# Expert weights in transfers with runs of 8 KB, and the two expert products in that order

## The chip, the cores and the metric

The kernel runs on one core of one Trainium2 chip. The metric is the device time of one execution in microseconds (us); lower is better. The core has a matmul engine (TensorE; PE for its matmuls, PEld for its weight loads), VectorE (DVE), ScalarE (ACT), GpSimd (POOL), and a sync engine (SP) that issues all transfers from the chip's memory (HBM). The transfers themselves are carried out by 16 DMA engines that work side by side.

## What is computed

One layer over 256 latent tokens and 256 context tokens, width 1024, all in float32: a mixer (one wide projection, a convolution branch, a gated linear attention branch, output projections) and then a mixture of experts, top 4 of 32, on the 256 latent tokens. The change concerns the experts only:

```python
def _clamped_swiglu(hid):
    x_glu = jnp.minimum(hid[..., ::2], SWIGLU_LIMIT)
    x_lin = jnp.clip(hid[..., 1::2], -SWIGLU_LIMIT, SWIGLU_LIMIT)
    return x_glu * jax.nn.sigmoid(SWIGLU_ALPHA * x_glu) * (x_lin + 1.0)
...
    hid = h_pad[rows] @ w1[e] + b1[e]        # w1[e]: 1024 x 2048 (w_exp_in)
    y = _clamped_swiglu(hid) @ w2[e] + b2[e] # w2[e]: 1024 x 1024 (w_exp_out)
    return acc.at[rows].add(y * wts[:, None].astype(y.dtype)), None
```

Even columns of the hidden layer are the gate, odd ones the linear part. One expert has 8 MB of w_exp_in and 4 MB of w_exp_out.

## The kernel before

The mixer runs first, on weights streamed through three buffers of 2 MB (`ring`). After the router, the selected tokens are cut into **items**: one expert and up to 128 of its token slots. With the inputs at hand there are 31 items. An item with at most 64 tokens is narrow and has a block A of 64 slots; a wide one has blocks A and B.

The weights of one item fill 12 buffers `unit0` to `unit11` of 1 MB. Units 0 to 7 hold w_exp_in and 8 to 11 w_exp_out. The 12 units are also all there is: unit n of the next item may be loaded as soon as TensorE has used unit n of this one (`unit_used` counts them), so the transfers can be at most one item ahead. SP issues them in the order 0 to 11 in `item_weights` (L849 to L863). One unit is `[128 partitions, UK=2 tiles, UN=1024 columns]`: each partition gets two runs of 4 KB. For w_exp_in a unit is two row tiles of one half (a "pair") of the 2048 columns, so that units 0 to 3 are pair 0 and units 4 to 7 are pair 1.

For one item TensorE runs in this order (`item_pe`, L752):

- `product` for pair 0, then pair 1 (L714 to L725): the 64 slots of a block are the stationary operand, and half of the 1024 columns go to PSUM partitions 0 to 63, the other half to 64 to 127 of the same bank. A call `pe.matmul` in float32 shows in the trace as two instructions. ACT copies each pair to `hid` (L1182): pair 0 while pair 1 is being multiplied, pair 1 afterwards.
- `transpose_weigh` (L749), then `transpose_hid` (L741): eight 128x128 transposes per block. `hid` is the stationary operand, read with a step, since gate and linear columns alternate: m runs over every second column.
- `gather` (L680): the tokens of the next item are picked with a one-hot matrix; ACT copies them to `xs`.
- `scatter_block` (L591): the result of the item before is added to the output. A narrow item scatters here; a wide one scatters A of the item before ahead of its transposes.
- the out product (L725 with `hs`) on units 8 to 11, when DVE has finished the activation (`swiglu`, L1584 to L1596) into `hs`. ACT and DVE then split its result into `y_hi` (L1211) and `y_lo` (L1613), which signals `y_out`.

The bias `b_exp_in` is transposed once during the mixer (L447), with the same step, into an order of columns that matches `hs` (`hid_tile`).

Of the kernel before, what the change touches and what calls it, by code (L numbers as in the profile page):

```python
# [36 lines left out]
P = 128  # L37
# [18 lines left out]
def build(nc, x, c, ctx_tokens, c_ctx, w_ada, b_ada, g_mix_norm, w_in, w_dw, b_dw, g_conv_ln, b_conv_ln,  # L56
          w_conv_out, w_alpha, b_alpha, g_gla_norm, w_gla_out, w_out, g_ffn_norm, w_router, b_router,
          w_exp_in, b_exp_in, w_exp_out, b_exp_out, g_final, out, debug=None):

    _, SEQ, D = x.shape  # L60
    LCTX = ctx_tokens.shape[1]
    T = LCTX + SEQ
    KT = D // P
# [43 lines left out]
    late = ada(2) + ada(3) + ada(4) + ada(5)  # L107
# [6 lines left out]
    NSTREAM = len(stream)  # L114
    NRING = 3
    MOD_DVE = 5
    UK, UN = 2, 2 * NF
    UPP = KT // UK
    PAIRS = 2 * FF // UN
    UPI = UPP * (PAIRS + 1)  # L120
    JH = FF // P // 2


# [3 lines left out]
    def at(name, kb, shape, dt=F32):  # L127
        return nc.alloc_sbuf_tensor_at(name, list(shape), dt, offset=base + int(kb * KB))
# [19 lines left out]
    ident = small("ident", [P, P])  # L148
# [36 lines left out]
    b1_rows = at("b1_rows", 92, [E, 2 * FF])  # L185
# [35 lines left out]
    m = at("m", 152, [P, LAT_TT, D])  # L221
# [18 lines left out]
    blocks = rt("blocks", [P, ITEMS_OF_ONE, E])  # L240
# [5 lines left out]
    rankT = rt("rankT", [E, LAT_TT, P])  # L246
    probT = rt("probT", [E, LAT_TT, P])

    unit = [at(f"unit{n}", 8 * n if n < 6 else 100 + 8 * (n - 6), [P, UK, UN]) for n in range(UPI)]
    hid = at("hid", 164, [P, 2, PAIRS, NF])  # L250
    xs = at("xs", 172, [P, KT, SLOTS])
    hs = at("hs", 176, [P, 2, 2 * JH, HALF_P])
# [15 lines left out]
    with stack:  # L268
        def sem(name):
            return stack.enter_context(nc.semaphore(name))  # L270
# [24 lines left out]
            return [sem(name + "_a"), sem(name + "_b")]  # L295

        unit_landed = [sem(f"unit_landed{n}") for n in range(UPI)]
        unit_used, items_done = sem("unit_used"), sem("items_done")
        hid_out, ht_full, ht_out, y_out = both("hid_out"), both("hidT_full"), both("hidT_out"), both("y_out")
        glu_ok, sig_ok, hs_ok = both("glu_ok"), both("sig_ok"), both("hs_ok")  # L300
        xs_full, xs_out = sem("xs_full"), sem("xs_out")
# [28 lines left out]

            return eng.value_load(item_wide[0:1, bass.ds(i, 1)], min_val=0, max_val=1)

        def hid_tile(slot):


            g, half = divmod(slot, 2)
            return (NF // P) * (g // 2) + 2 * half + g % 2


        chunk_used = []  # L340
# [3 lines left out]
        def _(pe):  # L344
# [96 lines left out]
            b = d_open()  # L441
            for part in range(2):
                for slot in range(FF // P):
                    j = hid_tile(slot)
                    cols = b1_rows[:, j * 2 * P:(j + 1) * 2 * P].rearrange("e (m two) -> e two m", two=2)[:, part, :]
                    g = part * (FF // P) + slot
                    ins = pe.transpose(b[:, g * E:(g + 1) * E], cols, ident[0:E, 0:E])  # L447
            ins.then_inc(d_full, 1)
            pe.wait_ge(bias_in, 5 * 16)

# [260 lines left out]
            gather((1,), xs0_banks)  # L711
            pe.wait_ge(d_empty, nd[0])

            def product(i, n, blocks, dst, tokens_of, uses=True):  # L714

                for m in range(UPP):
                    w = unit[n * UPP + m]
                    pe.wait_ge(unit_landed[n * UPP + m], i * 16 + 32)  # L720
                    for kk in range(UK):
                        k = m * UK + kk
                        for blk in blocks:
                            for half in range(2):
                                ins = pe.matmul(dst[blk][half * HALF_P:(half + 1) * HALF_P, :], tokens_of(blk, k),  # L725
                                                w[:, kk, half * NF:(half + 1) * NF],
                                                start=(k == 0), stop=(k == KT - 1), skip_group_check=True)
                    if uses:
                        ins.then_inc(unit_used, 1)
                return ins  # L730

            def transpose_hid(i, blk):


                pe.wait_ge(hid_out[blk], i * 2 + 2)
                dst = bank[6:8] if blk == B else bank[4:6]
                for part in range(2):
                    for g in range(JH):
                        pair, jj = divmod(g, 2)
                        cols = hid[:, blk, pair, jj * 2 * P:(jj + 1) * 2 * P].rearrange("s (m two) -> s two m", two=2)[:, part, :]  # L740
                        ins = pe.transpose(dst[part][:, g * P:(g + 1) * P], cols, ident[:, :])  # L741
                    ins.then_inc(ht_full[blk], 1)

# [8 lines left out]
            def item_pe(i, blocks):  # L752

                wide = B in blocks

                pe.wait_ge(xs_out, i * 2 + 2)
                if wide:
                    pe.wait_ge(sc_out, i + 1)
                for n in range(PAIRS):
                    if wide and n == 1:  # L760
                        pe.wait_ge(y_out[A], i + 1)
                    product(i, n, blocks, {A: bank[4 + n], B: bank[6 + n]},
                            lambda blk, k: xs[:, k, blk * HALF_P:(blk + 1) * HALF_P])
# [23 lines left out]
                place = {hid_tile(slot): slot for slot in range(FF // P)}  # L787
                hs_of = lambda blk, k: hs[:, blk, place[k], :]
                if wide:
                    pe.wait_ge(hs_ok[B], i + 1)  # L790
                    product(i, PAIRS, [B], {B: bank[5]}, hs_of, uses=False).then_inc(yb_full, 1)
                pe.wait_ge(xs_out, i * 2 + 3)
                pe.wait_ge(hs_ok[A], i + 1)
                product(i, PAIRS, [A], {A: bank[7]}, hs_of)
# [26 lines left out]
        def _(sp):  # L821
# [26 lines left out]

            def item_weights(e, refill=None, again=False, order=range(UPI), ready={}):  # L849


                w1 = w_exp_in[0][bass.ds(e, 1)].rearrange("a (t p) n -> (a p) t n", p=P)
                w2 = w_exp_out[0][bass.ds(e, 1)].rearrange("a (t p) n -> (a p) t n", p=P)
                for n in order:
                    pair, m = divmod(n, UPP)
                    src = w1[:, m * UK:(m + 1) * UK, pair * UN:(pair + 1) * UN] if pair < PAIRS else w2[:, m * UK:(m + 1) * UK, :]
                    if refill is not None:
                        sp.wait_ge(unit_used, refill * UPI + (n + 1 - UPI))
                    if again:
                        sp.wait_ge(unit_landed[n], 16)  # L860
                    for gate in ready.get(n, ()):
                        sp.wait_ge(*gate)
                    sp.dma_start(unit[n][:, :, :], src).then_inc(unit_landed[n], 16)  # L863


            slot_free = lambda n: [chunk_used[max(c for c in range(NSTREAM) if c % NRING == n // 2)]]
# [136 lines left out]
        def _(act):  # L1003
# [172 lines left out]
            def item_act(i, blocks):  # L1176

                wide = B in blocks
                for n in range(PAIRS):
                    act.wait_ge(unit_used, i * UPI + (n + 1) * UPP)  # L1180
                    for blk in blocks:
                        act.activation(hid[:, blk, n, :], bank[(6 if blk == B else 4) + n][:, :], ACT.Copy).then_inc(hid_out[blk], 1)  # L1182
                if not wide:
                    take_weights(i, bank[6])
                for blk in blocks:
                    act.wait_ge(glu_ok[blk], i + 1)
                    act.activation(sig[:, blk, :, :], swi[:, blk, 0, :, :], ACT.Sigmoid, scale=ALPHA).then_inc(sig_ok[blk], 1)  # L1187
# [495 lines left out]
```

## Time and profile before

| | |
|---|---|
| median of 3 runs | 1447.25 us (1446.67 to 1447.67) |
| the profiled execution | 1445.85 us |
| its span in the trace | 1444.1 us |
| TensorE matmuls busy | 1370.3 us, 95% of the span |
| DVE / ACT busy | 31% / 24% |
| DMA queue 1 busy | 81.2% of 16 engines' span |
| bytes moved | 465.93 MB, mean 323 GB/s |

The span is what the trace covers; the execution's own time is 1.75 us longer. The mixer and the router take the first 473 us, the experts the next 950 us, the final norm and the store the rest. Busy time of TensorE counts matmuls that are pipelined, so 95% doesn't by itself say what waits for what.

### The profile page before, as it was taken

What the parts mean: (1) busy time and instruction counts of PE and PEld (TensorE: products, weight loads), DVE (VectorE), ACT (ScalarE), POOL (GpSimd) and SP (SyncE); (2) the same over time, 40 slices, a digit from 0 to 9 for tenths busy, and PEclk for the clock granted to TensorE, in tenths of its full rate; (3) what the DMA queues carried; (4) which work ended last, traced back from release to release, by engine and by line L of the source; (5) the groups of instructions that cost most, each with busy time, mean ns of one, the idle gap of its engine ahead of it and who ended that gap; (6) DMA issues with size and microseconds to landing.
All of it is one profiled execution on the core that took longest, in us unless ns stands there. A gap on an engine that the chain in (4) does not pass through costs nothing.

```text
span 1444.1 us, 18715 instructions
## 1 busy us (share of the span) xinstructions
PE 1370.3 (95%) x6574; PEld 649.0 (45%) x6575; DVE 445.6 (31%) x930; ACT 350.2 (24%) x614; POOL 26.7 (2%) x72
## 2 busy tenths in 40 slices
PE   5999999999998899999999999999999999999995
PEld 2477644464434444444444443433344344445442
DVE  1116699983125212121212221212112121112113
ACT  3136601013011211222222222312222222223222
POOL 3000000001000000000000000000000000000001
PEclk9999999999999999999999999999999999999998
DMA  8433314441968996987999999999999999999994
GB/s 312 179 117 117 117 59 143 149 175 40 364 258 330 346 388 243 383 315 309 421 421 421 421 421 421 421 421 421 421 421 421 421 421 373 421 421 420 421 421 195
DMA packets 138777, 465.93 MB, mean 323 GB/s; under 512 B 8977, under 2 KB 9217, under 8 KB 138592
## 3 DMA queue, kind: packets, MB, share of 16 engines
q1 hardware_dynamic: 138752, 465.60, 81.2%
q8 instruction: 16, 0.26, 0.1%
q14 instruction: 9, 0.07, 0.0%
HBM read 464.52 MB, written 1.05 MB: 322 GB/s over the span
## 4 chain that ended last, share of the span: by engine, by line
PE 63%; SPq 19%; DMA 8%; DVE 3%; ACT 3%; issue 2%; POOL 0%; POOLq 0%; DVEq 0%; ACTq 0%
PE bank L725 30%; PE bank L370 19%; SPq L863 17%; DMA unit<-in_w_exp_in 7%; PE bank L680 5%; PE bank L591 2%; PE bank L741 2%; PE bank L398 1%; ACT hid L1182 1%; PE bank L531 1%; SPq L845 1%; PE bank L456 1%; PE bank L558 1%; PE bank L523 0%; DMA vec_rows<-in_b_ada 0%
## 5 line engine op out<-in xcount | busy, mean ns | idle before, releaser
L725 PE MATMUL bank<-unit,xs 128*64 128x512 f32 x2176 | 482.3, 596 | 22.6 <-DMA unit<-in_w_exp_in 17.4
L725 PEld LDWEIGHTS bank<-unit,xs 128*64 128x64 f32 x2176 | 152.9, 137 | 345.4 <-issue 287.8
L725 PE MATMUL bank<-unit,hs 128*64 128x512 f32 x1088 | 240.3, 595 | 0.0
L1584 DVE TENSOR_TENSOR swi<-bank,b1T 128x512 f32<-128x512 f32 x68 | 46.7, 687 | 428.5 <-PE bank L741 428.5
L725 PEld LDWEIGHTS bank<-unit,hs 128*64 128x64 f32 x1088 | 75.3, 137 | 148.5 <-issue 138.2
L1182 ACT ACTIVATE hid<-bank 128x512 f32<-128x512 f32 x68 | 40.0, 597 | 413.3 <-PE bank L725 413.3
L370 PE MATMUL bank<-weights,hT 128*128 128x512 f32 x320 | 137.7, 592 | 0.0
L680 PE MATMUL bank<-pick,h 128*128 128x128 f32 x1024 | 121.1, 277 | 1.8 <-DVE swi L1584 1.8
L680 PEld LDWEIGHTS bank<-pick,h 128*128 128x128 f32 x1024 | 118.3, 194 | 2.5 <-issue 2.3
L1325 DVE SCALAR_TENSOR_TENSOR yT_sq<-u,wdwT,yT_sq 128x256 f32<-128x256 f32 x240 | 116.4, 485 | 8.6
L1613 DVE SCALAR_TENSOR_TENSOR y_lo<-bank,slot_prob,y_hi 128x512 fp32r<-128x512 f32 x34 | 25.5, 751 | 242.4 <-ACT y_hi L1211 223.3
L370 PE MATMUL bank<-hT,weights 128*128 128x256 f32 (+1 forms) x384 | 99.1, 417 | 0.0
L370 PEld LDWEIGHTS bank<-weights,hT 128*128 128x128 f32 x320 | 60.6, 190 | 75.6 <-issue 75.6
L370 PEld LDWEIGHTS bank<-hT,weights 128*128 128x128 f32 x384 | 72.1, 190 | 30.3 <-issue 21.5
L1211 ACT ACTIVATE y_hi<-bank,slot_prob 128x512 fp32r<-128x512 f32 x31 | 21.3, 688 | 232.8 <-PE bank L725 232.8
L1164 ACT ACTIVATE xs<-bank 128x512 f32<-128x512 f32 x64 | 37.9, 597 | 55.5 <-PE bank L680 55.5
L741 PE MATMUL bank<-ident,hid 128*128 128x128 f32 x272 | 40.9, 295 | 3.1
L1182 ACT ACT_TABLE_LOAD x31 | 39.8, 1283 | 10.7 <-issue 10.7
L1187 ACT ACT_TABLE_LOAD x31 | 39.8, 1283 | 0.6
L741 PEld LDWEIGHTS bank<-ident,hid 128*128 128x128 f32 x272 | 35.0, 208 | 10.8 <-ACT hid L1182 10.8
L591 PE MATMUL bank<-y_hi,scatter 64*128 64x512 f32 x144 | 32.3, 443 | 1.7 <-DVE y_lo L1613 1.7
L370 PE MATMUL bank<-weights,mT 128*128 128x512 f32 x64 | 29.9, 622 | 2.2 <-issue 2.2
(272 smaller groups left out, 858.0 us busy)
## 6 DMA issues: line engine op xcount, KB each, us to landing
unit<-in_w_exp_in SPq DMA_DIRECT2D x248, 1024.0 KB, 17.3
unit<-in_w_exp_out SPq DMA_DIRECT2D x124, 1024.0 KB, 16.4
weights<-in_w_in SPq DMA_DIRECT2D x14, 2048.0 KB, 7.7
weights<-in_w_ada SPq DMA_DIRECT2D x12, 2048.0 KB, 10.2
weights<-in_w_gla_out SPq DMA_DIRECT2D x2, 2048.0 KB, 7.7
weights<-in_w_conv_out SPq DMA_DIRECT2D x2, 2048.0 KB, 14.7
weights<-in_w_out SPq DMA_DIRECT2D x2, 2048.0 KB, 10.9
b_ada_b<-in_b_ada SPq DMA_DIRECT2D x1, 2048.0 KB, 12.4
```

The costliest lines, as they stand in the source:

```text
L370: ins = pe.matmul(dst, lhs(k), rhs(k), start=(k == 0), stop=(k == KT - 1))
L591: ins = pe.matmul(bank[2 * t + half][:, :], scatter[rows, blk, t, :], part[rows, blk, :], start=first and part is y_hi, stop=last and part ...
L680: ins = pe.matmul(banks[half][:, kk * SLOTS:(kk + 1) * SLOTS], h2[:, t, k * P:(k + 1) * P], pick[:, t, :], start=(t == 0), stop=(t == LAT_ ...
L725: ins = pe.matmul(dst[blk][half * HALF_P:(half + 1) * HALF_P, :], tokens_of(blk, k), w[:, kk, half * NF:(half + 1) * NF], start=(k == 0), ...
L741: ins = pe.transpose(dst[part][:, g * P:(g + 1) * P], cols, ident[:, :])
L863: sp.dma_start(unit[n][:, :, :], src).then_inc(unit_landed[n], 16)
L1164: act.activation(xs[:, half * (KT // 2):(half + 1) * (KT // 2), :], banks[half][:, :].rearrange("p (k c) -> p k c", c=SLOTS), ACT.Copy).th ...
L1182: act.activation(hid[:, blk, n, :], bank[(6 if blk == B else 4) + n][:, :], ACT.Copy).then_inc(hid_out[blk], 1)
L1187: act.activation(sig[:, blk, :, :], swi[:, blk, 0, :, :], ACT.Sigmoid, scale=ALPHA).then_inc(sig_ok[blk], 1)
L1325: ins = dve.scalar_tensor_tensor(yv, rows(k), wdwT[:, ct, k:k + 1], yv, ALU.mult, ALU.add)
L1584: dve.tensor_tensor(dst, banks[part][:, :].rearrange("p (j c) -> p j c", c=HALF_P), b1, ALU.add).then_inc(ht_out[blk], 1)
L1613: dve.scalar_tensor_tensor(y_lo[:, blk, :], bank[5 if blk == B else 7][:, :], slot_prob[:, blk:blk + 1], y_hi[:, blk, :].bitcast(F32), ALU ...
```

## The change

A unit of w_exp_in is now one tile of 128 whole rows: each partition gets one run of 8 KB. A unit of w_exp_out is 256 rows, two neighbouring rows per partition, again one run of 8 KB. Sizes, buffers, count and order of the issues stay as they are.

The products follow. `into_hidden` goes over row tiles k on the outside and both pairs inside; only the last two tiles are taken pair by pair, so that pair 0 is complete four calls ahead of pair 1 (`pair0_full`, on which ACT now waits). Because rows of w_exp_out are now paired in a partition, the hidden columns that a stationary tile of `hs` must hold are every fourth one of a 512-column stretch instead of every second one of a 256-column stretch, gate and linear: the transposes of `hid` and of the bias read with a step of four elements. The wait for `y_out[A]` of a wide item moves from the start of pair 1 to the second half of the first row tile.

```diff
-    UK, UN = 2, 2 * NF
-    UPP = KT // UK
+    UN = 2 * NF
     PAIRS = 2 * FF // UN
-    UPI = UPP * (PAIRS + 1)
+    UW = PAIRS * UN
+    ROW2 = UW // D
+    BLOCKS = FF // (P * ROW2)
+    UPI = KT + BLOCKS
...
+            def into_hidden(i, blocks):
+                banks = {A: bank[4:6], B: bank[6:8]}
+                late = KT - 2
+                order = [(k, n) for k in range(late) for n in range(PAIRS)] + [(k, n) for n in range(PAIRS) for k in range(late, KT)]
+                for k, n in order:
+                    if n == 0:
+                        pe.wait_ge(unit_landed[k], i * 16 + 32)
+                    for blk in blocks:
+                        if blk == B and (k, n) == (0, PAIRS - 1):
+                            pe.wait_ge(y_out[A], i + 1)
+                        ins = both_halves(banks[blk][n], xs[:, k, blk * HALF_P:(blk + 1) * HALF_P], unit[k][:, n * UN:(n + 1) * UN], k)
+                    if n == PAIRS - 1:
+                        ins.then_inc(unit_used, 1)
+                    elif k == KT - 1:
+                        ins.then_inc(pair0_full, 1)
...
-                        pair, jj = divmod(g, 2)
-                        cols = hid[:, blk, pair, jj * 2 * P:(jj + 1) * 2 * P].rearrange("s (m two) -> s two m", two=2)[:, part, :]
+                        pair, r = divmod(g, 2)
+                        cols = hid[:, blk, pair, :].rearrange("s (m four) -> s four m", four=4)[:, 2 * r + part, :]
                         ins = pe.transpose(dst[part][:, g * P:(g + 1) * P], cols, ident[:, :])
...
-                w2 = w_exp_out[0][bass.ds(e, 1)].rearrange("a (t p) n -> (a p) t n", p=P)
+                w2 = w_exp_out[0][bass.ds(e, 1)].rearrange("a (m p r) n -> (a p) m (r n)", p=P, r=ROW2)
...
-                    src = w1[:, m * UK:(m + 1) * UK, pair * UN:(pair + 1) * UN] if pair < PAIRS else w2[:, m * UK:(m + 1) * UK, :]
+                    src = w1[:, n, :] if n < KT else w2[:, n - KT, :]
...
-                    act.wait_ge(unit_used, i * UPI + (n + 1) * UPP)
+                    act.wait_ge(*((pair0_full, i + 1) if n == 0 else (unit_used, i * UPI + KT)))
```

TensorE at the end of the product into the hidden layer of a narrow item (numbers behind `unit_` are those of the buffers: 147 is unit 0, 152 to 154 are units 5 to 7). Before:

```order
L725 MATMUL bank<-unit_152,xs 64x512 [waits unit_landed5]
L725 MATMUL bank<-unit_152,xs 64x512 x3
L725 MATMUL bank<-unit_153,xs 64x512 [waits unit_landed6]
L725 MATMUL bank<-unit_153,xs 64x512 x3
L725 MATMUL bank<-unit_154,xs 64x512 [waits unit_landed7]
L725 MATMUL bank<-unit_154,xs 64x512 x3
```

And now:

```order
L719 MATMUL bank<-unit_152,xs 64x512 [waits unit_landed5]
L719 MATMUL bank<-unit_152,xs 64x512 x3
L719 MATMUL bank<-unit_153,xs 64x512 [waits unit_landed6]
L719 MATMUL bank<-unit_153,xs 64x512
L719 MATMUL bank<-unit_154,xs 64x512 [waits unit_landed7]
L719 MATMUL bank<-unit_154,xs 64x512
L719 MATMUL bank<-unit_153,xs 64x512 x2
L719 MATMUL bank<-unit_154,xs 64x512 x2
```

Behind the wait for unit 7 there stood four calls; now there stand six, two of them on unit 6.

ACT in a narrow item, around the copies of the hidden layer. Before:

```order
L1180 ISA
L1182 ACT_TABLE_LOAD
L1182 ACTIVATE hid<-bank 128x512 [waits unit_used]
L1180 REGISTER_ALU
L1182 ACTIVATE hid<-bank 128x512 [waits unit_used]
```

And now:

```order
L1194 REGISTER_ALU
L1196 ACT_TABLE_LOAD
L1196 ACTIVATE hid<-bank 128x512 [waits hid_pair0_full]
L1194 ISA
L1196 ACTIVATE hid<-bank 128x512 [waits unit_used]
```

The order is the same; the first copy waits for a signal that comes later in the item than the old one.

## Rows read from the trace of the kernel before

**Rows 1.** From the page: packets of all transfers; chain of waits by engine.

```profile
DMA packets 138777, 465.93 MB, mean 323 GB/s; under 512 B 8977, under 2 KB 9217, under 8 KB 138592
...
PE 63%; SPq 19%; DMA 8%; DVE 3%; ACT 3%; issue 2%; POOL 0%; POOLq 0%; DVEq 0%; ACTq 0%
```

**Rows 2.** Windows view: start:end, length, busy by engine, PE clock, DMA share, GB/s.

```profile
14.00:24.00 10.00, 5.75 (x29) 0.98 (x22) 2.74 (x4) 5.42 (x10) 1.22 (x2) 1.00 1.05 409
310.00:315.20 5.20, 5.20 (x28) 4.02 (x26) 4.59 (x12) 0.00 (x0) 0.00 (x0) 1.00 1.06 447
900.00:1100.00 200.00, 189.01 (x1006) 83.22 (x1008) 40.85 (x84) 49.06 (x83) 0.00 (x0) 1.00 1.02 421
```

**Rows 3.** Timeline of TensorE, start us, length us: one narrow item without waits.

```profile
1232.60 13.90 PE L725 MATMUL bank<-unit,xs 128*64 128x512 f32 x64
...
1253.07 7.09 PE L725 MATMUL bank<-unit,hs 128*64 128x512 f32 x32
1259.99 1.46 PE L725 MATMUL bank<-unit,xs 128*64 128x512 f32 x6
```

**Rows 4.** Windows view, L749 alone (four per item): PE busy, PEld busy, clock, DMA.

```profile
473.00:662.89 189.89, 3.17 (x20) 2.20 (x20) 0.99 0.84 319
662.89:1147.62 484.73, 11.16 (x68) 7.13 (x68) 1.00 1.02 421
1204.00:1420.00 216.00, 5.25 (x32) 3.35 (x32) 1.00 1.02 420
```

**Rows 5.** Chain of waits in order of time: start us, us, what.

```profile
745.20 3.63 PE bank L812 x8
...
1141.05 0.61 ACT hid L1182
```

**Rows 6.** Timeline of TensorE: the last narrow item before the late wide item.

```profile
1139.06 1.94 PE L725 MATMUL bank<-unit,xs 128*64 128x512 f32 x8 [0.54 <-DMA unit<-in_w_exp_in]
...
1147.56 1.51 PE L725 MATMUL bank<-unit,hs 128*64 128x512 f32 x6
```

**Rows 7.** Timeline of TensorE: the products of the last two items.

```profile
1369.53 12.19 PE L725 MATMUL bank<-unit,xs 128*64 128x512 f32 x56
...
1397.61 8.88 PE L725 MATMUL bank<-unit,xs 128*64 128x512 f32 x40
...
1413.94 0.66 PE L749 MATMUL bank<-ident,weigh 128*128 128x128 f32 x4
```

**Rows 8.** Timeline of SP: issues of w_exp_in units, start us, us for the group.

```profile
664.94 12.38 SPq L863 DMA_DIRECT2D unit<-in_w_exp_in  x8
1207.28 12.38 SPq L863 DMA_DIRECT2D unit<-in_w_exp_in  x8
```

**Rows 9.** Timeline of TensorE's weight loads for transposes, start us, length of the group.

```profile
36.59 0.57 PEld L439 LDWEIGHTS bank<-ident,wdw_rows 31*128 31x128 f32 x8 [1.20 <-DMA b_rows<-in_b_exp_in]
37.08 1.99 PEld L447 LDWEIGHTS bank<-ident,b_rows 32*128 32x128 f32 x16
1247.20 1.04 PEld L741 LDWEIGHTS bank<-ident,hid 128*128 128x128 f32 x8 [0.35 <-ACT hid L1182]
```

**Rows 10.** One line's instructions: duration ns min/median/max of the loads.

```profile
L439 PEld LDWEIGHTS bank<-ident,wdw_rows x8: 135/137/138, 36.6 to 37.0; 31*128 31x128 f32 x8
L741 PEld LDWEIGHTS bank<-ident,hid x272: 194/209/219, 488.2 to 1415.5; 128*128 128x128 f32 x136
```

**Rows 11.** Timeline, a wide item: transposes of both blocks, then the gather.

```profile
562.68 1.99 PEld L741 LDWEIGHTS bank<-ident,hid 128*128 128x128 f32 x16 [0.36 <-ACT hid L1182]
565.46 0.71 PE L680 MATMUL bank<-pick,h 128*128 128x128 f32 x4 [0.59 <-DVE swi L1584]
```

**Rows 12.** Timeline: end of `y_out[A]`'s chain, beside the next item's product.

```profile
885.74 8.75 PE L725 MATMUL bank<-unit,xs 128*64 128x512 f32 x40
886.76 0.75 DVE L1613 SCALAR_TENSOR_TENSOR y_lo<-bank,slot_prob,y_hi 128x512 fp32r<-128x512 f32 x1 [7.31 <-ACT y_hi L1211]
```

**Rows 13.** Chain of waits in order of time, in the mixer: what follows the bias transposes.

```profile
40.20 9.25 PE bank L456 x32
```

More of the change, by code:

```diff
@@ L247, in build @@
     probT = rt("probT", [E, LAT_TT, P])
-    unit = [at(f"unit{n}", 8 * n if n < 6 else 100 + 8 * (n - 6), [P, UK, UN]) for n in range(UPI)]
+    unit = [at(f"unit{n}", 8 * n if n < 6 else 100 + 8 * (n - 6), [P, UW]) for n in range(UPI)]
     hid = at("hid", 164, [P, 2, PAIRS, NF])
@@ L297, in build @@
         unit_landed = [sem(f"unit_landed{n}") for n in range(UPI)]
-        unit_used, items_done = sem("unit_used"), sem("items_done")
+        unit_used, items_done, pair0_full = sem("unit_used"), sem("items_done"), sem("hid_pair0_full")
         hid_out, ht_full, ht_out, y_out = both("hid_out"), both("hidT_full"), both("hidT_out"), both("y_out")
@@ L331, in item_of, with hid_cols @@
             return eng.value_load(item_wide[0:1, bass.ds(i, 1)], min_val=0, max_val=1)
-        def hid_tile(slot):
+        def hid_cols(rows, slot, part):
             g, half = divmod(slot, 2)
-            return (NF // P) * (g // 2) + 2 * half + g % 2
+            pair, r = divmod(g, 2)
+            first = pair * UN + half * NF
+            return rows[:, first:first + NF].rearrange("s (m four) -> s four m", four=4)[:, 2 * r + part, :]
         chunk_used = []
@@ L443, in _ @@
                 for slot in range(FF // P):
-                    j = hid_tile(slot)
-                    cols = b1_rows[:, j * 2 * P:(j + 1) * 2 * P].rearrange("e (m two) -> e two m", two=2)[:, part, :]
                     g = part * (FF // P) + slot
-                    ins = pe.transpose(b[:, g * E:(g + 1) * E], cols, ident[0:E, 0:E])
+                    ins = pe.transpose(b[:, g * E:(g + 1) * E], hid_cols(b1_rows, slot, part), ident[0:E, 0:E])
             ins.then_inc(d_full, 1)
@@ L712, in _, with both_halves @@
             pe.wait_ge(d_empty, nd[0])
[L714 to L727, printed above, removed]
+            def both_halves(out, lhs, w, k):
+                for half in range(2):
+                    ins = pe.matmul(out[half * HALF_P:(half + 1) * HALF_P, :], lhs, w[:, half * NF:(half + 1) * NF],
+                                    start=(k == 0), stop=(k == KT - 1), skip_group_check=True)
+                return ins
@@ L728, in product, with out_of_hidden @@
+            def out_of_hidden(i, blk, dst, uses=True):
+                for m in range(BLOCKS):
+                    pe.wait_ge(unit_landed[KT + m], i * 16 + 32)
+                    pair, half = divmod(m, 2)
+                    for r in range(ROW2):
+                        slot = 2 * (2 * pair + r) + half
+                        ins = both_halves(dst, hs[:, blk, slot, :], unit[KT + m][:, r * D:(r + 1) * D], m * ROW2 + r)
                     if uses:
@@ L738, in transpose_hid @@
                     for g in range(JH):
-                        pair, jj = divmod(g, 2)
-                        cols = hid[:, blk, pair, jj * 2 * P:(jj + 1) * 2 * P].rearrange("s (m two) -> s two m", two=2)[:, part, :]
+                        pair, r = divmod(g, 2)
+                        cols = hid[:, blk, pair, :].rearrange("s (m four) -> s four m", four=4)[:, 2 * r + part, :]
                         ins = pe.transpose(dst[part][:, g * P:(g + 1) * P], cols, ident[:, :])
@@ L758, in item_pe @@
                     pe.wait_ge(sc_out, i + 1)
[L759 to L763, printed above, removed]
+                into_hidden(i, blocks)
                 if wide:
@@ L785, in item_pe @@
                     scatter_block(A)
-                place = {hid_tile(slot): slot for slot in range(FF // P)}
-                hs_of = lambda blk, k: hs[:, blk, place[k], :]
                 if wide:
                     pe.wait_ge(hs_ok[B], i + 1)
-                    product(i, PAIRS, [B], {B: bank[5]}, hs_of, uses=False).then_inc(yb_full, 1)
+                    out_of_hidden(i, B, bank[5], uses=False).then_inc(yb_full, 1)
                 pe.wait_ge(xs_out, i * 2 + 3)
                 pe.wait_ge(hs_ok[A], i + 1)
-                product(i, PAIRS, [A], {A: bank[7]}, hs_of)
+                out_of_hidden(i, A, bank[7])
                 if wide:
@@ L852, in item_weights @@
                 w1 = w_exp_in[0][bass.ds(e, 1)].rearrange("a (t p) n -> (a p) t n", p=P)
-                w2 = w_exp_out[0][bass.ds(e, 1)].rearrange("a (t p) n -> (a p) t n", p=P)
+                w2 = w_exp_out[0][bass.ds(e, 1)].rearrange("a (m p r) n -> (a p) m (r n)", p=P, r=ROW2)
                 for n in order:
-                    pair, m = divmod(n, UPP)
-                    src = w1[:, m * UK:(m + 1) * UK, pair * UN:(pair + 1) * UN] if pair < PAIRS else w2[:, m * UK:(m + 1) * UK, :]
+                    src = w1[:, n, :] if n < KT else w2[:, n - KT, :]
                     if refill is not None:
@@ L862, in item_weights @@
                         sp.wait_ge(*gate)
-                    sp.dma_start(unit[n][:, :, :], src).then_inc(unit_landed[n], 16)
+                    sp.dma_start(unit[n][:, :], src).then_inc(unit_landed[n], 16)
             slot_free = lambda n: [chunk_used[max(c for c in range(NSTREAM) if c % NRING == n // 2)]]
```

## Prediction

> **What bounds the kernel now.** I read the page first, then the chain of waits, then windows and timelines. The chain lies on TensorE for 63% of the span, on SP's queue for 19% and on transfers for 8% [rows 1]: two limits take turns. The DMA engines move 421 GB/s without a gap over 200 us of expert work [rows 2], so an item's 12 units (12.583 MB) take 12.583/421 = 29.89 us, 2.491 us a unit. TensorE alone needs 1259.99 - 1232.60 = 27.39 us for a narrow item [rows 3]. So narrow items are bound by transfers once the twelve buffers' lead is used up, and a wide item, with twice the products, lets the transfers catch up.
>
> How much of the time is that? The transpose of `weigh`, four per item, counts them [rows 4]: 5 items, then 17 narrow ones from 662.89, then a wide one, then 8 narrow ones from 1204 on. From the product start at 662.89 to the out product of the 17th item at 1147.56 [rows 6] are 484.7 us. TensorE's own part is 17 x 27.39 less the out product (1259.99 - 1253.07 = 6.92 [rows 3]), plus 3.63 for a piece that runs once [rows 5]: 462.3 us. The stall is 22.4 us. In the last eight items the product starts are 1397.61 - 1369.53 = 28.08 apart once, 0.69 over 27.39, and the last product takes 1413.94 - 1397.61 = 16.33 against about 13.83, 2.5 over [rows 3, 7]: a stall of 3.2 us. **Faster transfers can give back 25.6 us and no more**; in the other items TensorE is the limit, and there each of its operations counts in full.
>
> **The transfers.** Bytes, issues and their order stay; packets of 4 KB become half as many of 8 KB. 185 packets of 8 KB and more (138777 less 138592) are in the trace [rows 1], so a long run isn't cut into 4 KB pieces. The price of a longer run follows from two rates: with runs of 2 KB 409 GB/s, with 4 KB 421 [rows 2]. Per engine, 2048/(409/16) = 80.1 ns and 4096/(421/16) = 155.7 ns; the second 2 KB cost 75.6. A run of 8 KB is then 155.7 + 2 x 75.6 = 306.9 ns, 427 GB/s: 2.456 us a unit, 0.035 less. Bounds: no gain at one end; at the other the window with a 16 KB run per partition, 447 GB/s [rows 2], in which all partitions read the same row and whole packets are booked at their start; it would lift the limit off the transfers altogether. I take 427, since the two ordinary rows lie on one line. Both 4 KB patterns, every second half row (w_exp_in) and whole rows (w_exp_out), run inside that 421, so I expect nothing from the memory's side.
>
> Where transfers bound: between the first issue behind 662.89 (664.94, [rows 8]) and the last unit of w_exp_in that the 17th item waits for lie 15 whole items and 8 units, 188 units: 188 x 0.035 = 6.6 us less. In the last eight items 6 x 12 + 8 = 80 units: 2.8 us less.
>
> The Trainium skill, page "Perfetto Trace Analysis", section "DMA Optimizations", holds that batching transfers from 2 KB to 4 KB or 8 KB can dramatically improve throughput. From 2 KB to 4 KB the windows show 3%, and the sum above takes 1.4% for the next step.
>
> **The transposes.** The change makes TensorE read `hid` with a step of four elements instead of two; the transposes have `hid` as stationary operand, so it is the weight load that pays. Weight loads for transposes [rows 9, 10]: contiguous, (0.57 - 0.137)/7 = 0.062 us from start to start; with a step of two (1.99 - 0.209)/15 = 0.119 for the bias (with `hid`'s 0.209 for one load) and (1.04 - 0.209)/7 = 0.119 for `hid`. Here the load sets the pace: the bias transposes have a moving operand of only 32 columns and go no faster. No row shows a step of four. At one end it costs nothing more (0.119), at the other it doubles again (0.238). The first step cost 0.057 us per added element; the same for two more gives 0.119 + 0.112 = 0.231. I take 0.231, because the loads have grown with the distance read and no row shows them levelling off. Eight transposes of a narrow item: **+0.90 us**, wholly on TensorE's path, since ACT, DVE and the gather all wait for them. A wide item has 16: 562.68 + 16 x 0.231 = 566.38 instead of the gather's start at 565.46 [rows 11], +0.92. The loads of the 16 bias transposes end at 37.08 + 1.99 = 39.07 [rows 9], with 16 x 0.112 = 1.8 more at 40.9, 0.7 behind the 40.20 at which the next matmuls now start [rows 13]: +0.7.
>
> The Trainium skill, page "Advanced Engine Details and Errata", section "Memory Cachelines", speaks against the change: SBUF has lines of 16 bytes, and at least two accesses must hit a line to hide its latency. A step of four float32 is one hit per line, a step of two is two. By it the price is real; that a step of two already costs 0.057 us over a contiguous read is more than the rule grants.
>
> **The order of the products.** Same calls, same operands; neighbouring calls now change banks. The wide items' products do so already, at the same pace, so nothing. Pair 0 is complete when four calls are left; four calls take 13.90/8 = 1.74 us [rows 3], ACT's copy 0.61 [rows 5]: hidden. But where a transfer bounds, six calls stand behind the wait for unit 7 instead of four: **+0.87 us**, once at the end of each transfer-bound stretch, since inside one the lead absorbs it. The wait for `y_out[A]` in a wide item comes 1.74 us into the product; `y_out` is there at 887.51, 1.77 us behind a product start of 885.74, plus signals [rows 12]: 0.14 us at each of three wide items, 0.4 in all. Queued behind that wait is all of TensorE's work, but nobody else.
>
> **The sum**, against 1445.85 us (span 1444.1; the median of the runs is 1.4 above, so I add the difference to 1447.25):
>
> - first five items, three narrow and two wide, and the bias: 3 x 0.90 + 2 x (0.92 + 0.14) + 0.7 = +5.5;
> - stretch of 17 items: transfers -6.6, then +0.87 and one set of transposes +0.90 behind the last wait: -4.9. TensorE alone would give 462.3 + 17 x 0.90 = 477.6 against 479.8, so transfers still bound, barely;
> - wide item: +1.1;
> - last eight items: TensorE +7.2, less the stall of 3.2 that goes: +4.0. Transfers no longer bound there.
>
> Total **+5.7 us: 1453 us**. The transfers do get faster; most of the stall that this would save is taken by slower transposes, which are paid also where no transfer was ever late.
>
> **Rivals.** *A: a step of four loads as fast as a step of two.* For it: 0.119 us for both stepped operands, of 32 and of 128 partitions, may be the pace of any stepped read. Then only -6.6 + 0.87, -2.8 + 0.87 and +0.4 remain: -7.3, **1440**. *B: something in between.* The total is about 15 times the price per narrow item less 8.5; it is zero at 0.57 us per item, 71 ns per transpose. From 47 to 91 ns it ends within 2.9 us of before: **1447**. *C: transposes as forecast and packets that bring nothing*, because memory or the pipes set the 421: the stretch of 17 ends 0.87 + 0.90 later instead of 4.9 earlier, **1460**. Against it speaks the rise from 409 to 421. *D: transfers much faster than 427*: with fast transposes the whole stall goes, down to 1422; with slow ones 2 us below the forecast.
>
> **Chances.** Forecast 0.55 (own range 1449 to 1457), A 0.23, B 0.12, C 0.05, D with fast transposes 0.05. About 0.2%, 2.9 us, is what a measurement of this kernel can tell from no change. Slower: 0.50 of the forecast and C, 0.55. Within: B and 0.05 of the forecast's low end, 0.17. Faster: A and D, 0.28. The range must hold both A and the forecast: 1438 to 1458.
>
> **What would show it.** The loads of L741's successor: 8 in about 1.9 us instead of 1.04; this decides between the forecast and A. A transfer-bound window: 427 GB/s instead of 421, and packets "under 8 KB" down by about 95,000. An undisturbed narrow item: 28.3 us instead of 27.39. No waits for transfers in the last eight items, short ones in the stretch of 17. If the loads stay at 1.04 us, A holds and the prediction is wrong in sign; if the windows still show 421, C does.

## The result, and the profile of the changed kernel

| | before | after |
|---|---|---|
| median of the runs, us | 1447.47 (1446.67 to 1449.78, 6 runs) | 1436.51 (1432.39 to 1440.54, 6 runs) |
| the profiled execution, us | 1445.85 (span 1444.1) | 1437.19 (span 1435.4) |

The changed kernel takes 0.9929 of the time before, with a 95% interval of 0.9911 to 0.9946: 0.7% faster, where I had forecast 0.4% slower. The median also lies under the low end of my range, 1438 us.

From the page of the changed kernel: engines, packets, the chain of waits, and the issues of w_exp_in with the time to landing.

```profile
PE 1366.2 (95%) x6574; PEld 651.4 (45%) x6575; DVE 445.7 (31%) x930; ACT 350.1 (24%) x614; POOL 26.6 (2%) x72
...
DMA packets 91161, 465.93 MB, mean 325 GB/s; under 512 B 8977, under 2 KB 9217, under 8 KB 43360
...
PE 72%; DMA 17%; ACT 3%; DVE 3%; SPq 2%; issue 1%; POOL 0%; POOLq 0%; DVEq 0%; ACTq 0%
...
unit<-in_w_exp_in SPq DMA_DIRECT2D x248, 1024.0 KB, 16.6
```

The same bytes go in fewer packets: 138592 - 43360 = 95232 fewer under 8 KB than in [rows 1]. The chain still has two kinds of stretches, but more of it is TensorE's, 72% for 63%. SP's queue fell from 19% to 2% and the transfers rose from 8% to 17%; taken together the two went from 27% to 19%.

Windows of the changed kernel, columns as in [rows 2]; the second group holds the transposes of `weigh` alone, as in [rows 4].

```profile
14.00:24.00 10.00, 5.41 (x27) 1.21 (x20) 2.74 (x4) 5.67 (x10) 1.22 (x2) 0.71 1.05 409
900.00:1100.00 200.00, 190.42 (x1024) 85.63 (x1024) 40.85 (x84) 49.05 (x83) 0.00 (x0) 1.00 1.01 427
```

```profile
663.73:1141.16 477.43, 11.15 (x68) 7.12 (x68) 1.00 1.01 427
```

The window at 900 us moves 427 GB/s where it moved 421. The weights of the mixer at 14 us, which the change leaves alone, still come at 409. The stretch of 17 narrow items (68 transposes, four per item) lasts 477.43 us where it lasted 484.73.

The loads of the transposes of `hid` and of the bias, both with the new step (timeline of TensorE's weight loads in the changed kernel: start, us).

```profile
37.29 2.00 PEld L449 LDWEIGHTS bank<-ident,b_rows 32*128 32x128 f32 x16
...
1240.90 1.04 PEld L762 LDWEIGHTS bank<-ident,hid 128*128 128x128 f32 x8 [0.35 <-ACT hid L1196]
```

Here is the surprise. Eight loads of `hid` with a step of four take 1.04 us, exactly what eight took with a step of two in [rows 9], where I had forecast 1.9. Sixteen loads of the bias take 2.00 us instead of 1.99. So nothing is paid where I had put most of the price. The chain of waits shows that a whole narrow item has kept its length:

```profile
1219.45 20.77 PE bank L719 x96
...
1246.84 20.77 PE bank L719 x96
...
1274.21 20.78 PE bank L719 x96
```

From one start to the next are 27.39 and 27.37 us, against 27.39 of before [rows 3]. The last narrow item of the stretch, timeline of TensorE:

```profile
1129.32 1.08 PE L719 MATMUL bank<-unit,xs 128*64 128x512 f32 x4 [0.28 <-DMA unit<-in_w_exp_in]
1131.73 2.80 PE L719 MATMUL bank<-unit,xs 128*64 128x512 f32 x12 [1.33 <-DMA unit<-in_w_exp_in]
...
1141.09 2.37 PE L719 MATMUL bank<-unit,hs 128*64 128x512 f32 x10
```

After the wait for the last unit of w_exp_in stand 12 records, six calls, where four calls stood. From there to the out product are 1141.09 - 1131.73 = 9.36 us; in [rows 6] it was 1147.56 - 1139.06 = 8.50. That is the 0.86 us that the new order costs where a transfer bounds.

**Where the time came from.** The chain of waits gives the start of each item, so both spans can be cut at the same places (us):

| stretch | before | after | difference | forecast |
|---|---|---|---|---|
| up to the first item's product | 473.59 | 474.36 | +0.77 | +0.7 |
| first five items | 189.30 | 189.37 | +0.07 | +4.8 |
| 17 narrow items | 484.73 | 477.43 | -7.30 | -4.9 |
| wide item | 57.61 | 57.77 | +0.16 | +1.1 |
| last eight items | 215.42 | 213.07 | -2.35 | +4.0 |

The sum, -8.65, is the difference of the two spans (-8.7). The +0.77 at the start isn't the bias: its loads are as short as before. Among other traces of the same changed kernel this start lies between 473.0 and 474.4, so it is spread.

### The profile page after: what moved, and what is told of

Same layout as the page of the kernel before. It is cut to its first block, busy times and chain, and to the rows that moved or that the text cites. A ratio compares the mean times of both kernels' runs of the same rounds, so it can differ in the third digit from the quotient of the medians.

```text
span 1435.4 us, 18681 instructions
## 1 busy us (share of the span) xinstructions
PE 1366.2 (95%) x6574; PEld 651.4 (45%) x6575; DVE 445.7 (31%) x930; ACT 350.1 (24%) x614; POOL 26.6 (2%) x72
## 2 busy tenths in 40 slices
DMA packets 91161, 465.93 MB, mean 325 GB/s; under 512 B 8977, under 2 KB 9217, under 8 KB 43360
## 3 DMA queue, kind: packets, MB, share of 16 engines
HBM read 464.52 MB, written 1.05 MB: 324 GB/s over the span
## 4 chain that ended last, share of the span: by engine, by line
PE 72%; DMA 17%; ACT 3%; DVE 3%; SPq 2%; issue 1%; POOL 0%; POOLq 0%; DVEq 0%; ACTq 0%
PE bank L719 38%; PE bank L374 19%; DMA unit<-in_w_exp_in 16%; PE bank L682 6%; PE bank L593 2%; PE bank L762 2%; PE bank L402 1%; ACT hid L1196 1%; PE bank L533 1%; PE bank L458 1%; SPq L860 1%; PE bank L560 1%; SPq L877 1%; PE bank L525 0%; ACT L1092 0%
```

## Experiments

My theory after the result: a load with a step of four costs what one with a step of two does, and the gain is the stall that the longer runs give back, less the six calls behind unit 7. Its rivals: the new order of the products makes the gain; the length of the runs has little to do with it; a step of four is dear only for some operands or clocks; the stall isn't what I took it for. The ratios below are against runs of the kernel before that were taken beside each experiment (medians from 1445.73 to 1447.58 us), so they needn't match a ratio to 1447.47.

**The changed kernel again** (no edit).

> The changed kernel once more, on one chip with the next three and the kernel before. If its gain is real and not that of one chip, it stays 0.5 to 1.0% under before (1433 to 1440 us beside 1447). In its trace the transfer-bound windows move 427 GB/s, the loads of the hid transposes take 1.04 us for eight. Its first runs spread over 8 us where before spread over 3: if that comes from the half clock of TensorE early in the program, a slower run has a lower mean granted clock, and the spread is there in the kernel before too; if it comes from the expert part, the stretch of 17 narrow items differs in length between two traces.

Measured: 1436.64 us (1432.78 to 1442.22), 0.9936 of the kernel before (0.9915 to 0.9958). Its stretch of 17 lasts 477.25 us, its window from 900 to 1100 us moves 427 GB/s, and eight loads of `hid` take 1.04 us. The result stands. The six times spread over 9 us, and a longer time goes with a lower mean granted clock of TensorE: 0.992 at 1432.78 us, 0.982 at 1442.22. The kernel before has the same spread, 1441.93 us at 0.991 to 1453.08 at 0.983. A second repetition, run later beside the last experiments:

> The changed kernel beside the next one on the same chip: 1433 to 1442 us. Two groups of times some 3 us apart or more would go with the pause of TensorE after its first item: at most 2.8 us long it leaves the clock whole, at 3.4 us and more the next product's start runs at half clock and costs 1.7 us more.

Measured: 1436.52 us (1435.06 to 1438.85), 0.9922 (0.9905 to 0.9940); stretch of 17: 477.96 us. The six times don't fall into two groups. The traced execution had a pause of 4.02 us and then 15.67 us for the product, as the expectation had it for a long pause.

**Shorter runs, everything else as changed.** Each unit is brought by two transfers, each with half of every row, so runs are 4 KB again; the order of the products and the step of four stay, and the waits count two transfers per unit.

```diff
-                    sp.dma_start(unit[n][:, :], src).then_inc(unit_landed[n], 16)
+                    for c in range(2):
+                        cs = slice(c * (UW // 2), (c + 1) * (UW // 2))
+                        sp.dma_start(unit[n][:, cs], src[:, cs] if n < KT else w2[:, n - KT, cs]).then_inc(unit_landed[n], 16)
```

> The changed kernel with each unit loaded as two transfers of half rows, so runs of 4 KB, everything else the same (order of products, step of four). Theory (the gain comes from the run length alone): transfer-bound windows fall back to 421 GB/s or slightly less for the extra completions, and the time returns to that of the kernel before, plus 1 to 4 us for the later end of pair 0 and the added completions: 1447 to 1451 us. Rival (half or more of the gain comes from the new order of the products or from fewer, larger accesses in memory): at or below 1443 us.

Measured: 1452.46 us (1446.02 to 1455.66), 1.0036 of before (1.0022 to 1.0050), 1.5 us above the range that I had expected. With four transfers per unit (the same edit with 4, runs of 2 KB):

> The changed kernel with each unit loaded as four transfers of quarter rows, runs of 2 KB. Theory (time per run is linear in its length, 80.1 ns for 2 KB, and each transfer adds a completion of about 9 ns): a unit takes 32 x 80.1 + 3 x 9 = 2.59 us, 405 to 409 GB/s, 31.1 us per item; against 2.491 in the kernel before, 188 x 0.1 + 80 x 0.1 = 27 us slower than before, about 1475 us. Rival (issuing 48 transfers per item becomes the limit on SP): lower rate, above 1485 us.

Measured: 1478.61 us (1477.49 to 1481.05), 1.0223 (1.0195 to 1.0251), 3.6 us above the theory and well under the rival's 1485. The windows, first of the kernel with two transfers, then of that with four:

```profile
900.00:1100.00 200.00, 188.58 (x1004) 84.03 (x1002) 39.15 (x80) 48.37 (x83) 0.00 (x0) 0.99 1.03 420
```

```profile
900.00:1100.00 200.00, 181.47 (x940) 76.70 (x936) 36.88 (x77) 44.48 (x74) 0.00 (x0) 0.99 1.05 406
```

With runs of 4 KB the rate is back at 420 GB/s, and with 2 KB at 406. The gain hangs on the length of the runs, and without it the changed kernel is slower than before. Twice the issues per unit cost little: where transfers bound, an item takes (1142.46 - 1052.59)/3 = 29.957 us between two waits for unit 7, and (1139.06 - 929.81)/7 = 29.893 in the kernel before.

The kernel with two transfers lost more than the six calls explain: its stretch of 17 is 488.36 us and its last eight items 219.01, each 3.6 over before. The timeline shows a part of that which I had not looked for:

```profile
1140.02 1.08 PE L719 MATMUL bank<-unit,xs 128*64 128x512 f32 x4 [0.61 <-DMA unit<-in_w_exp_in]
1142.46 4.49 PE L719 MATMUL bank<-unit,xs 128*64 128x512 f32 x12 [1.37 <-DMA unit<-in_w_exp_in]
...
1419.24 4.49 PE L719 MATMUL bank<-unit,xs 128*64 128x512 f32 x12 [1.38 <-DMA unit<-in_w_exp_in]
```

```profile
1142.40:1147.00 4.60, 4.54 (x13) 1.27 (x14) 0.00 (x0) 0.60 (x1) 0.00 (x0) 0.63 1.03 422
```

The six calls take 4.49 us instead of 2.80, in both stretches, and the window over the first (second group) has a mean granted clock of 0.63. TensorE ran at its lower level, 1.2 GHz, for most of it, after idle gaps of 0.61 and 1.37 us with four matmul records between them. The gaps alone don't decide it: in the same trace the same pair of gaps stands ahead of the six calls nine times, and six times they take 2.79 or 2.80 us. What makes the difference stays open. At the end of a stretch the lower clock costs 1.69 us. With the 0.86 of the order that is 2.55 of the 3.6. In the stretch of 17 the last 1.1 is the transfers' own: from its start to the last unit's arrival are 1142.46 - 665.22 = 477.24 us, 1.07 more than before, and 188/12 items at 0.064 us more each make 1.0 of it. In the last eight items the same price covers 0.4 of the 1.0 left; the rest has no row.

**Only w_exp_in with long runs.** w_exp_out keeps its old layout, in runs of 4 KB; `hid` and the bias are read with a step of two again, and the tiles of `hs` are taken in the old order. The lines that matter:

```diff
-                w2 = w_exp_out[0][bass.ds(e, 1)].rearrange("a (m p r) n -> (a p) m (r n)", p=P, r=ROW2)
+                w2 = w_exp_out[0][bass.ds(e, 1)].rearrange("a (t p) n -> (a p) t n", p=P)
...
-                        cols = hid[:, blk, pair, :].rearrange("s (m four) -> s four m", four=4)[:, 2 * r + part, :]
+                        cols = hid[:, blk, pair, r * 2 * P:(r + 1) * 2 * P].rearrange("s (m two) -> s two m", two=2)[:, part, :]
```

> One part of the change alone: whole rows of 8 KB for w_exp_in, while w_exp_out keeps its runs of 4 KB and the transposes their step of two. Theory (the gain is in the runs, 0.038 us per unit where transfers bound): of the 188 units of the stretch of 17 items 60 are w_exp_out's, of the 80 of the last eight items 24; so 60 x 0.038 = 2.3 us and up to 0.9 us of the gain are missing, 2 to 4 us slower than the changed kernel, still 6 to 8 under before. Rival (the step of four costs something after all): as fast as the changed kernel or faster.

Measured: 1439.22 us (1437.30 to 1445.73), 0.9958 (0.9942 to 0.9973). The stretch of 17 takes 480.34 us, 2.9 over the changed kernel's 477.43 and 2.4 over the longest of its repetitions. The start of the piece behind the wait for unit 7, in the chain of waits, shows why: first two items of the kernel before (seven items apart), then of the changed kernel (six apart), then of this one (seven apart):

```profile
929.81 1.95 PE bank L725 x8
...
1139.06 1.96 PE bank L725 x8
```

```profile
955.13 2.82 PE bank L719 x12
...
1131.73 2.82 PE bank L719 x12
```

```profile
925.26 2.82 PE bank L722 x12
...
1132.36 2.82 PE bank L722 x12
```

An item takes 209.25/7 = 29.89 us, 176.60/6 = 29.43 and 207.10/7 = 29.59. The changed kernel saves 0.46 us per item; with a third of the units back in 4 KB runs, at the same number of transfers, 0.15 of it is lost, a third. So the length of the runs is the cause, and not the number of transfers. Had the step of four been dear, this kernel would have been the faster one, since it goes without it. It isn't: its median is the higher one, though the intervals of the two ratios still touch, and its undisturbed narrow items take 27.36 and 27.38 us, no less than the changed kernel's. The runs of both weights count, and the step doesn't.

**The step by itself.** Extra transposes, 8 with each of several steps, into a bank that is overwritten afterwards. The first place for them was at 38 us, beside the bias; the second was in the mixer's out projection (here the lines for a step of four):

```diff
+                    for _ in range(8 if g == 0 and src is o_sb else 0):
+                        pe.transpose(b[:, 0:P], src[:, 0, 0:4 * P].rearrange("e (m s) -> e s m", s=4)[:, 0, :], ident[:, :])
```

> The changed kernel with 88 transposes added in the mixer, ahead of the bias transposes: eight each of the bias rows (32 partitions) with a step of 1, 2, 3, 4, 8 and 16 elements and eight each of the normalized tokens (128 partitions) with a step of 1, 2, 3, 4 and 8; their results are overwritten. Theory now (any step above one costs the same, one column in a fixed time): start to start 0.06 us for a step of 1 and about 0.12 us for 2, 3, 4, 8 and 16 alike. Theory of the prediction (the price grows with the distance read): 0.231 us for 4, more for 8 and 16. Theory of lines of four elements (each load of a new line pays): 3 in between, 4, 8 and 16 equal and clearly over 2.

Measured at the first place: the eight loads of `b_rows` take 0.97, 1.05, 1.00, 1.05, 0.97 and 0.97 us with steps of 1, 2, 3, 4, 8 and 16. The contiguous ones are no faster; the window from 36 to 48 us has a granted clock of 0.50, 1.2 GHz. That decides nothing between a step of two and one of four at full clock, so the same was done where the clock is 1.00:

> The first look at steps ran mostly at TensorE's half clock, where a contiguous load is as slow as a stepped one. Here eight transposes each with a step of 1, 2, 3, 4 and 8 elements stand ahead of the transposes of o_sb, where the granted clock was 1.00 (128 partitions, 128 moving columns, results overwritten). Theory now (any step above one costs the same): loads of about 140 ns for a step of 1 and about 210 ns for 2, 3, 4 and 8; start to start 0.106 us (the matmul's pace) and 0.119 us. Theory of lines of four elements: 4 and 8 clearly over 2, at 0.2 us and more.

Measured, in the view of one line's loads (duration in ns: least, median, most), for steps of 1, 2, 3, 4 and 8:

```profile
L388 PEld LDWEIGHTS bank<-ident,o_sb x8: 139/140/142, 338.3 to 339.0; 128*128 128x128 f32 x8
...
L390 PEld LDWEIGHTS bank<-ident,o_sb x8: 195/209/209, 339.1 to 339.9; 128*128 128x128 f32 x8
...
L392 PEld LDWEIGHTS bank<-ident,o_sb x8: 198/199/208, 340.0 to 340.8; 128*128 128x128 f32 x8
...
L394 PEld LDWEIGHTS bank<-ident,o_sb x8: 205/209/211, 341.0 to 341.8; 128*128 128x128 f32 x8
...
L396 PEld LDWEIGHTS bank<-ident,o_sb x8: 195/196/203, 341.9 to 342.7; 128*128 128x128 f32 x8
```

A contiguous load takes 140 ns and the medians of the stepped ones are 196 to 209. For these float32 loads of 128 columns it is a single surcharge for leaving contiguous reads, not a price per element of distance. From start to start, with matmuls of 128 columns as for `hid`, the surcharge is smaller still: the timeline has 0.86 us for the eight contiguous loads, (0.86 - 0.140)/7 = 0.103 us each, and 1.00 to 1.04 us for the stepped ones, 0.115 to 0.119. The Trainium skill, page "Advanced Engine Details and Errata", section "Memory Cachelines", asks for at least two hits on a line of 16 bytes to hide its latency, which would make steps of four and more dearer than two. These loads don't show that: 209 ns with two hits, 209 with one, and 196 with a step of eight. The measurement decides.

**Two places in the order of the products.** `late` says from which k on pair 0 goes first; with KT - 1 four calls stand behind unit 7, with KT - 4 ten.

```diff
-                late = KT - 2
+                late = KT - 1
```

> Only the last row tile is taken pair by pair instead of the last two, so four calls stand behind the wait for unit 7 as in the kernel before, not six. Theory (the six calls cost 0.87 us behind the last wait of a transfer-bound stretch): about 1 us less than the changed kernel, 0.9 of it in the stretch of 17 items. Pair 0 is then complete only two calls, 0.87 us, before pair 1, and ACT's copy of 0.61 us is still covered. Rival (the copy is no longer covered): up to 0.3 us more per narrow item that TensorE bounds, about 3 to 5 us slower.

Measured: 1434.74 us (1431.48 to 1437.69), 0.9917 (0.9898 to 0.9937). Behind the last wait are 1137.02 - 1128.53 = 8.49 us. The stretch of 17 takes 475.78. The copy is still covered: undisturbed narrow items take 27.37 and 27.38 us.

> The last four row tiles are taken pair by pair instead of the last two: ten calls stand behind the wait for unit 7 instead of six. Theory: 1.74 us more at the end of each stretch that transfers bound, once or twice: 1.7 to 3 us slower than the changed kernel. Rival (calls behind the wait are absorbed by the lead everywhere): no difference.

Measured with KT - 4: 1441.03 us (1438.27 to 1443.65), 0.9956 (0.9944 to 0.9969). Behind the last wait are 1142.29 - 1131.21 = 11.08 us. The tail follows the number of calls: 8.49, 9.36 and 11.08 for four, six and ten, 0.43 us a call, TensorE's pace in [rows 3]. The stretch with four calls was 1.65 shorter than after's, and only 0.87 of that is accounted for, hence once more:

> Only the last row tile taken pair by pair, once more. Theory: 1.5 us less than the changed kernel in the stretch of 17 items (475.8 us in its first trace beside 477.3 and 477.4), nothing elsewhere: 1 to 2 us under again2's median, within the spread of both. Rival (its first result was chance): no difference in the length of that stretch.

Measured: 1435.12 us (1431.65 to 1437.59), 0.9912 (0.9893 to 0.9931), with the tail again 8.50 but the stretch 477.86. The four-call tail is real, 0.87 us shorter; the rest of the first run's advantage was spread in the transfers, whose last unit lands 467.2 us after the stretch's start in that run and 469.3 in this one. The rival holds for the length of the stretch. Both medians lie 1.4 to 1.9 us below the changed kernel's two beside them, the expected direction, but the intervals overlap. It is the version that I would keep, yet it isn't shown to beat the changed kernel.

**One unit less per item.** This kernel loads the twelfth unit, a quarter of w_exp_out's rows, for the first item only; every later item multiplies with those old weights, so their transfer is left out of the computation. TensorE's work stays whole.

```diff
+                    if refill is not None and n == UPI - 1:
+                        sp.sem_inc(unit_landed[n], 16)
+                        continue
```

> The changed kernel, but unit 11 (the last quarter of w_exp_out) isn't loaded again after the first item, so the output isn't the reference's. 11/12 of the bytes: 11 x 2.453 = 27.0 us per item, less than TensorE's 27.39. Theory (what is left of the stall is all transfer-bound): no waits for transfers, the stretch of 17 items takes TensorE's own 462.3 us instead of 477.4, the last eight items lose 0.8 us, 15 to 16 us less than the changed kernel: about 1421 us. Rival (other waits take over, ACT or DVE): less than 10 us less.

Measured: 1421.87 us (1418.07 to 1425.08), 0.9840 (0.9810 to 0.9871). The stretch of 17 takes 462.39 us, and the last eight items 212.17. No product waits for a transfer any more. The window of it:

```profile
900.00:1100.00 200.00, 199.22 (x1092) 92.45 (x1092) 43.71 (x90) 51.55 (x88) 0.00 (x0) 1.00 1.01 421
```

The 421 GB/s here are no limit of the transfers: eleven units (11.534 MB) in an item of 27.39 us are 421. TensorE is busy 199.22 of 200 us. So the floor that I had worked out for the stretch, 462.3 us, was right to 0.1 us, and the changed kernel still stands 15.0 us above it there. The waits of the changed kernel's products for transfers in the view of the waits, from 480 us on (us in total, times, longest), and two of them in the timeline of TensorE:

```profile
PE bank L719 <- DMA unit<-in_w_exp_in: 12.4, 16, 1.4
```

```profile
1011.58 1.08 PE L719 MATMUL bank<-unit,xs 128*64 128x512 f32 x4 [0.26 <-DMA unit<-in_w_exp_in]
1013.99 2.79 PE L719 MATMUL bank<-unit,xs 128*64 128x512 f32 x12 [1.34 <-DMA unit<-in_w_exp_in]
...
1041.01 1.08 PE L719 MATMUL bank<-unit,xs 128*64 128x512 f32 x4 [0.27 <-DMA unit<-in_w_exp_in]
```

Fifteen of the 16 lie in the stretch, from 925.69 us on, two in an item; the first nine items there wait for nothing. One item lasts 1041.01 - 1011.58 = 29.43 us, 2.04 over the 27.39, of which the two brackets hold 1.60. The rest is that a group's length runs to the end of its last matmul: four records take 1.08 us alone, but 4 x 0.217 = 0.87 in a row, and 0.21 is missing from each wait. So 15 waits of 11.8 us in total and 15 x 0.21 make the 15.0.

## Why the prediction failed, point by point

**The step that failed is the price of the transposes.** I had written that a step of four would cost 0.231 us a load "because the loads have grown with the distance read and no row shows them levelling off". Two points, contiguous and a step of two, had to carry a line through a third, and the line was wrong: the price is a surcharge of 0.057 us from start to start for the first step and nothing for more. Nor did all of that 0.057 belong to `hid`: the contiguous row behind it was of matmuls with 31 columns, and with 128 columns a contiguous load takes 0.103 us from start to start. From start to start a load takes (1.04 - 0.209)/7 = 0.119 us with a step of two in [rows 9] and the same with a step of four in the changed kernel. This one term held +0.9 per narrow item, and turned -7.3 into +5.7. Measured, it is nothing: eight loads take the same 1.04 us, and an undisturbed narrow item the same 27.39. The end at 0.119 was in my working as rival A, at 1440 us and a chance of 0.23; I picked the far end between two that no row decided.

**The rate: right.** 427 GB/s forecast, 427 measured. The rule behind it, a run's time is linear in its length, also holds in the experiments: 406 (2 KB), 420 (4 KB), 427 (8 KB). The Trainium skill, page "Perfetto Trace Analysis", section "DMA Optimizations", holds that batching transfers of 2 KB into 4 or 8 KB can improve throughput dramatically. Here the transfers stay at 256 KB and more, only their runs grow, and the whole step from 2 to 8 KB is 21 GB/s, 5%.

**What the transfers save: a little undersized.** Forecast 6.6 us in the stretch of 17. From the start of the stretch to the last unit's arrival were 1139.06 - 662.89 = 476.17 us and are 1131.73 - 663.73 = 468.00: 8.2 less. Per unit the saving is 0.46/12 = 0.038 us by the lengths of the items above, where I had 0.035; the whole-number rates of the windows can't carry a third digit of their difference. That makes 7.2 us for 188 units. The last 1.0 has no row, and is within the spread: among six traces with runs of 8 KB throughout, the last unit lands 467.2 to 469.3 us after the stretch's start, and before has one trace only. With the shortened transfers and the longer tail, -8.2 + 0.86, the stretch should be 7.3 shorter, and it is.

**The tail: right.** Forecast +0.87 for six calls instead of four, measured +0.86, and 0.43 us a call in three versions.

**TensorE's own part and the stall: right.** 462.3 forecast, 462.39 measured without the twelfth unit. Of the stall of 22.4 us, 15.0 are left; of the 3.2 in the last eight items, 213.07 - 212.17 = 0.9. I had the latter gone altogether, but only because the slow transposes would have covered it; rival A's -2.8 + 0.87 = -1.9 stands against the measured -2.35.

**The small ones.** The wait for `y_out[A]`: forecast +0.14 in each wide item. In the changed kernel the weight loads of a wide item's product wait 0.8 us for `y_lo`, and not in the kernel before. One wide item's products in the chain of waits of the changed kernel:

```profile
605.95 34.64 PE bank L719 x160
```

Before they took 34.48 us, 0.16 less; the late wide item is longer by the same 0.16 (57.77 for 57.61). The change of banks between neighbouring calls costs nothing, as said: eleven's narrow items keep 27.39 us. The copy of pair 0 stays hidden.

**What the sum would have been.** With 0.119 us in place of 0.231 the forecast is rival A's, 1440 us, 3.5 above the median and above its interval, which reaches from 0.9911 to 0.9946 of 1447.47, 1434.6 to 1439.7. Between the two profiled executions it misses by 1.4 us: 1.6 too little saved in the stretch of 17 and 0.4 in the last eight, 0.6 the other way ahead of them. The other 2.1 us are no step of the sum: the medians differ by 11.0 us and the two executions by 8.7, and 0.2 of those 2.3 is that before's median rose with three more runs.

## What to carry to other kernels

Ask of every extrapolated price whether it grows or merely switches on: two points don't say, and where such a term decides the sign, no chance should lean on the dear end without a row. Here the cheap end was the true one. A longer run gave 0.038 us per unit, and its worth is the stall that lies there and no more; count that stall first, from TensorE's own time per item. In a stretch where transfers bound, keep the number of calls behind the last unit's wait small, for each is paid there once in full.

## What the runs showed of the hardware that I had not expected

**Steps in a weight load.** For float32 transposes of 128 columns at full clock, 140 ns contiguous, 196 to 209 ns (medians) for steps of 2, 3, 4 and 8.

**Pauses that take the clock along.** After the first item TensorE has a pause that the profile puts down to "issue". Three views: the chain of waits of the changed kernel, a window of it, and the chain of its first repetition:

```profile
501.96 3.42 issue
505.38 15.67 PE bank L719 x64
```

```profile
505.00:510.00 5.00, 4.62 (x14) 1.51 (x16) 0.99 (x4) 0.00 (x0) 0.00 (x0) 0.66 1.03 426
```

```profile
501.45 2.20 issue
503.65 13.97 PE bank L719 x64
```

With 3.42 us of pause the next 64 matmul records take 15.67 us, and the window over their start has a granted clock of 0.66, so a good part runs at 1.2 GHz; with 2.20 us of pause they take 13.97, and the same window has a granted clock of 1.00. The kernel before had 3.70 and 15.67. The difference, 1.70 us of products and 1.22 of pause, goes with the execution, not with the kernel, and is all of the 2.9 us between the first five items of after (189.37) and of its repetition (186.44). Why the pause lasts longer in some executions has no row. What lets the clock fall isn't settled by these runs either: after the shorter gaps in the kernel with two transfers per unit it fell three times and stayed up six times.
